# Softmax denominators moved from the weights into the matrix they are transposed with (hybrid trunk, attention layer)

**Profiler page.** The page is one execution under the profiler, slowest core; times in us unless marked ns, Lnnn a source line. Parts: engine busy times, 40 slices in busy tenths (PEclk is TensorE's granted clock), DMA queues, the critical chain, the costliest instruction groups (busy, mean ns, idle before and its releaser), DMA issues.

```text
span 1160.5 us, 14653 instructions
## 1 busy us (share of the span) xinstructions
PE 1059.0 (91%) x5590; PEld 664.0 (57%) x5590; DVE 559.9 (48%) x1319; ACT 291.0 (25%) x506; POOL 117.5 (10%) x163
## 2 busy tenths in 40 slices
PE   7999999998599989997799999998975999999973
PEld 6888888887233423432498987787852333333321
DVE  3863576546633323323856444426476333333337
ACT  3343312132112211213222333323421211111110
POOL 5010000000211111111000000000001111111110
PEclk9999999999899999998899999999997999999987
DMA  8364333287879999996522422221696899999934
GB/s 209 108 132 86 73 73 111 93 347 289 312 295 420 424 424 425 424 424 253 217 73 73 145 73 73 73 73 38 248 390 235 348 424 424 424 424 424 424 140 189
DMA packets 73335, 285.92 MB, mean 246 GB/s; under 512 B 10984, under 2 KB 27384, under 8 KB 47536
## 3 DMA queue, kind: packets, MB, share of 16 engines
q1 hardware_dynamic: 57520, 234.90, 53.6%
q10 hardware_dynamic: 4896, 31.46, 6.6%
q0 software_dynamic: 10848, 18.61, 4.7%
HBM read 281.77 MB, written 23.08 MB: 263 GB/s over the span
## 4 chain that ended last, share of the span: by engine, by line
PE 62%; DMA 16%; SPq 8%; DVE 7%; ACT 4%; issue 2%; ACTq 0%; POOL 0%; POOLq 0%; DVEq 0%
PE bank L1697 14%; PE bank L2032 13%; PE bank L1900 12%; DMA wgu<-in_w_up 11%; PE bank L1928 5%; SPq L448 5%; SPq L453 3%; PE bank L1920 2%; DMA y<-y_rows 2%; PE bank L1715 2%; PE bank L1888 2%; PE bank L1801 2%; DMA raw<-in_w_in_even 2%; PE bank L1786 1%; PE bank L1724 1%
## 5 line engine op out<-in xcount | busy, mean ns | idle before, releaser
L1900 PE MATMUL bank<-wgu,xgt 128*64 128x512 f32 x992 | 232.6, 608 | 20.5 <-DMA wgu<-in_w_up 17.1
L1900 PEld LDWEIGHTS bank<-wgu,xgt 128*64 128x64 f32 x992 | 77.9, 140 | 161.2 <-issue 151.0
L997 DVE TENSOR_TENSOR wl<-raw,wh 128x2048 fp32r<-128x2048 f32 x37 | 84.8, 2291 | 129.2 <-ACT wh L701 129.2
L1928 PE MATMUL bank<-wd,htt 128*64 128x512 f32 x496 | 116.9, 598 | 0.0
L701 ACT ACTIVATE wh<-raw 128x2048 fp32r<-128x2048 f32 x37 | 70.8, 1912 | 153.4 <-PE bank L1697 98.8
L1381 DVE TENSOR_TENSOR hh<-sg,bank 128x256 f32<-128x256 f32 x32 | 13.5, 421 | 162.7 <-ACT sg L852 162.7
L1386 DVE COPY yt<-bank 128x512 f32<-128x512 f32 x32 | 22.1, 692 | 138.3 <-PE bank L1928 138.3
L1928 PEld LDWEIGHTS bank<-wd,htt 128*64 128x64 f32 x496 | 33.8, 136 | 79.1 <-issue 79.1
L852 ACT ACTIVATE sg<-bank 128x256 f32<-128x256 f32 x32 | 12.3, 384 | 214.2 <-PE bank L1900 214.2
L2032 PE MATMUL bank<-xt_hi,wh 128*128 128x512 f32 x160 | 63.4, 396 | 0.6 <-DVE qg L1515 0.6
L2032 PE MATMUL bank<-xt_hi,wl 128*128 128x512 f32 x160 | 62.3, 390 | 0.0
(11 more groups left out here) (353 smaller groups left out, 1887.5 us busy)
## 6 DMA issues: line engine op xcount, KB each, us to landing
wgu<-in_w_gate SPq DMA_DIRECT2D x62, 1024.0 KB, 20.0
wgu<-in_w_up SPq DMA_DIRECT2D x62, 1024.0 KB, 22.9
wd<-in_w_down SPq DMA_DIRECT2D x36, 1024.0 KB, 24.3
wd<-in_w_down ACTq DMA_DIRECT2D x26, 1024.0 KB, 11.9
raw<-in_w_in_even SPq DMA_DIRECT2D x15, 1024.0 KB, 8.0
raw<-in_w_in_odd SPq DMA_DIRECT2D x28, 512.0 KB, 4.4
y<-y_rows SPq DMA_DIRECT2D x8, 1024.0 KB, 8.5
h<-in_x SPq DMA_DIRECT2D x8, 512.0 KB, 4.9
```

The source lines that it names most:

```text
L997: dve.tensor_tensor(wl[slot][:, :, :], raw_of(u, slot)[:, :, :], wh[slot][:, :, :], ALU.subtract)\
L1900: ins = pe.matmul(bank[2][B * b:B * (b + 1), :], xgt[:, k, B * b:B * (b + 1)], w, start=(k == 0), stop=(k == KT - 1))
L1928: ins = pe.matmul(bank[5 + n][B * b:B * (b + 1), :], htt[:, k, B * b:B * (b + 1)], w[:, n * 512:(n + 1) * 512], start=False, stop=(k == 1))
```

**Old kernel.**

| what | before |
|---|---|
| median of 3 runs | 1160.79 us (1159.74 to 1162.35) |
| the profiled execution: its time, and the span of its trace | 1162.35 us, 1160.5 us |
| TensorE matmul busy, of the span | 1059.0 us, 91% |
| VectorE busy | 559.9 us, 48% |
| ScalarE busy | 291.0 us, 25% |
| granted TensorE clock, mean over the span | 0.967 of full speed |
| 650 to 840 us: TensorE, VectorE, ScalarE busy | 186.56, 89.52, 64.70 us of 190 |

**Computes.**

```python
s = jnp.einsum('brhnqd,brhnkd->brhnqk', qb, kk) * (dh ** -0.5) + bias[:, None]
s = jnp.where(valid, s, -jnp.inf)
m = jnp.max(s, -1, keepdims=True)
p = jnp.exp(s - m)
den = jnp.sum(p, -1)
o = jnp.einsum('brhnqk,brhnkd->brhnqd', p, vv) / den[..., None]
...
wts = jax.nn.softmax(jnp.stack(lses, 0), axis=0)
y = jnp.einsum('gbth,gbthd->bthd', wts, jnp.stack(outs, 0))
return y.reshape(B, T, DIL_W).astype(x.dtype) @ w_out
```

**Change tried.** The weights are no longer divided. VectorE takes the reciprocal of the two row sums as before, but multiplies the identity matrix with it, which gives a diagonal matrix of 128x128 for each head (`dg`, two buffers a head). TensorE then multiplies each block of undivided weights with that diagonal in an ordinary float32 matmul, where it transposed divided weights with the identity. The stationary operand (the block of weights) and the number and shape of the TensorE instructions stay. The semaphore is renamed, the order of all work stays.

```diff
         z = Zone(20480 - 3 * KB, 3 * KB)
+        dg = [[z.take(f"dg{i}{b}", [P, P], f32) for b in range(2)] for i in range(2)]
         mm = z.take("mm", [P, 16, 2, 2], f32)
...
-            def divide(n):
+            def diagonals(n):
                 dve.wait_ge(p_ready, n + 1)
                 link(dve.reciprocal(rd[:, n, :], dn[:, n, :]))
-                lo = 0 if n % NT else P
                 for b in range(2):
-                    p = sc[n % 2][b][:, lo:T]
-                    ins = dve.tensor_scalar(p, p, rd[:, n, b:b + 1], None, ALU.mult)
-                ins.then_inc(pn_ready, 1)
+                    ins = dve.tensor_scalar(dg[n % 2][b][:, :], ident[:, :], rd[:, n, b:b + 1], None, ALU.mult)
+                ins.then_inc(dg_ready, 1)
...
             def weights_t(n):
                 t, st = n % NT, 4 + 2 * (n % 2)
-                pe.wait_ge(pn_ready, n + 1)
+                pe.wait_ge(dg_ready, n + 1)
                 for k in range(0 if t else 1, 4):
                     for b in range(2):
-                        ins = pe.transpose(bank[st + b][:, k * P:(k + 1) * P], sc[n % 2][b][:, k * P:(k + 1) * P],
-                                           ident[:, :])
+                        ins = pe.matmul(bank[st + b][:, k * P:(k + 1) * P], sc[n % 2][b][:, k * P:(k + 1) * P],
+                                        dg[n % 2][b][:, :], start=True, stop=True)
                 ins.then_inc(t_ready, 1)
```

More of the change, by code:

```diff
@@ L358, in trunk @@
             ("odd_weights_t", "odd_wt_act", "odd_wt_dve", "odd_heads_out"))
-        pn_ready, yh, yl = sem("odd_weights_divided"), sem("odd_y_hi"), sem("odd_y_lo")
+        dg_ready, yh, yl = sem("odd_diagonals"), sem("odd_y_hi"), sem("odd_y_lo")
         out_stored = sem("out_stored")
@@ L1576, in _ @@
                 if 6 <= m < 14:
-                    divide(m - 6)
+                    diagonals(m - 6)
                 if m in (10, 14):
@@ L1583, in _ @@
             biased(8)
-            divide(8)
+            diagonals(8)
             biased(9)
             keep_weights(8)
-            divide(9)
+            diagonals(9)
             biased(10)
             keep_weights(9)
-            divide(10)
+            diagonals(10)
             biased(11)
             keep_weights(10)
-            divide(11)
+            diagonals(11)
             split_unit(U_WOUT2, 0)
@@ L1596, in _ @@
             keep_weights(11)
-            divide(12)
+            diagonals(12)
             keep_odd(8, 0)
@@ L1600, in _ @@
             keep_weights(12)
-            divide(13)
+            diagonals(13)
             keep_odd(8, 1)
@@ L1604, in _ @@
             keep_weights(13)
-            divide(14)
+            diagonals(14)
             biased(15)
             keep_weights(14)
-            divide(15)
+            diagonals(15)
             heads_lo(2)
```

**After the run.** Run time went up by 0.78%.

| | before | changed |
|---|---|---|
| median (lowest to highest), 5 runs each | 1162.35 us (1159.74 to 1165.05) | 1170.38 us (1168.15 to 1175.60) |
| ratio, 95% interval | 1 | 1.0078 (1.0056 to 1.0098) |
| span of the trace | 1160.5 us | 1169.4 us |
| TensorE matmul busy, instructions | 1059.0 us, 5590 | 1073.6 us, 5710 |
| VectorE busy | 559.9 us | 555.0 us |

The account below looks back on a forecast made before the run. TensorE was taken to bound the kernel from 650 to 840 us; 0.56 us of waits and perhaps 0.4 us passed on made about 1.0 us, taken as 0.8 us because of the experts' weight waits: 1160.0 us, between 1157.9 and 1162.2 us.

Parts of the forecast that it names:

- TensorE's work would stay the same: Turning the blocks on TensorE: 120 instructions cost the same, 0.112 us apiece as matmuls against 0.117 us as transposes.
- The strongest way to the other side: Blocks among the projection's matmuls: matmuls or weight loads 0.05 us slower for each of 120, 1166.8 us; slower, chance 0.08.
- VectorE's lighter work would save about 1.0 us on the path: Attention: 0.56 us from TensorE's waits for the division, perhaps 0.4 us from delays passed on through ScalarE.
- The two waits for the division: TensorE's only waits for VectorE's division, 0.15 and 0.41 us: both should go, giving 0.56 us.
- the 0.4 us that was to be passed on to the waits for ScalarE's copies: Next step's biased scores come earlier, through exp shortening TensorE's later waits of 0.37 and 2.07 us: perhaps 0.4 us.
- VectorE's relief itself: Division on VectorE: 0.88 us becomes about 0.4 us, freeing 0.48 us a step, 7 to 8 us over 16 steps.
- the long wait of TensorE, 2.07 us for ScalarE's copy: Attention: stays for the most part, as a weight unit's conversion and split, left alone by the change, stand behind it.

**Why the prediction was wrong.**

**The main cause.** Each 128x128 block that was turned by one TensorE instruction as a transpose takes two as an ordinary float32 matmul, each about as long as the transpose (278 and 281 ns in the mean): 120 blocks, 240 instructions instead of 120, busy 30.1 us instead of 16.6 us, on the engine that is busy 98% of the attention stretch (from step 1 to the last 60 matmuls of the output projection), which went from 169.5 to 178.1 us. With only that done to the kernel before, division kept and matmuls with the identity in place of transposes, the time rose by a ratio of 1.0108 (1.0092 to 1.0125), no less than by the change itself. With the change kept but the operands in float32r, for which a matmul is one instruction, the ratio was 1.0004 (0.9989 to 1.0020). The change as made measured 1.0078 (1.0056 to 1.0098), about 9 us slower.

**That TensorE's work would stay the same, was wrong, and it is the step that failed.** The prediction compared eight transposes in 1.09 us with twenty ordinary float32 matmuls in 2.40 us and took both counts for operations of the source. The twenty are ten: the source line multiplies ten blocks for a head, 80 for the eight heads, and the trace of before has 160 instructions on it (durations are minimum, median and maximum in ns):

```profile
L1801 PE MATMUL bank<-v,pt x160: 270/275/275, 117.6 to 228.7; 128*128 128x129 f32 x80, 128*128 128x128 f32 x80
```

The 0.112 us were right for an instruction and half of the price of a matmul. With the count checked, the same rows give 120 x 0.112 = 13.4 us more; measured were 30.11 - 16.57 = 13.5 us.

The Trainium skill, "TensorE: Matmul & The Clock Gate", in its section "Terms", says that the transpose mode of trn2 is four times faster for FP32, which speaks against giving up the transpose. The trace agrees in direction and gives a factor of two for blocks of 128 columns: two instructions against one of the same length.

**The strongest way to the other side was named with too small a price.** It said that the ordinary matmuls, or their weight loads, might be slower than transposes by 0.05 us apiece, 6 us in all; a time more than 0.2% longer had a chance of 0.08. The way was right, a dearer operation on the bounding engine, but not how it comes about: the instructions are no slower, there are twice as many. The weight loads did get slower, 0.192 us against 0.140, but with float32r they were as slow and the loss was gone. A block costs 0.112 us more of TensorE work. In the stretch that made TensorE's line for the blocks 12.9 us busier, and the stretch 8.6 us longer: 2.7 us fell into its idle time, and an estimated 1.3 us came back from the clock.

**That VectorE's lighter work would save about 1.0 us on the path, came out near in size, but only one of its two parts is seen.** With the diagonals made and the transposes kept, the stretch was 0.7 us shorter; under twice the TensorE instructions the saving was 0.9 us (178.95 to 178.08 us), each from one pair of traces. The two waits for the division, 0.15 and 0.41 us, no longer show, as forecast. Of the 0.4 us that was to be passed on to the waits for ScalarE's copies, little is seen: 0.37 us became 0.26, and 2.07 became 2.16. VectorE's relief itself was overestimated, 7 to 8 us forecast and 13.59 - 7.73 = 5.9 us found on the lines of the division, because two overlapped scalings of the identity took 0.48 us and not 0.4, and the division of a step with fewer keys took 0.75 and not 0.88. Neither mattered: VectorE is busy about half of the stretch.

**That the long wait of TensorE, 2.07 us for ScalarE's copy, would stay, held without the second instruction only.** With the transposes kept it was 2.16 us; with 240 instructions it shrank to 0.60 us. The chain behind it, which holds the conversion and split of a weight unit (1.81 and 2.29 us in both kernels), kept its length: from the start of TensorE's scores to the end of the wait it took 12.8 us before (797.03 to 809.79) and 12.7 us in the changed kernel (803.36 to 816.06), and TensorE had more work of its own within it.

**The clock behind that wait had no term.** In the kernel before, TensorE runs at half clock (0.50, 1.2 GHz) for 3.39 us behind the 2.07 us, which made that step longer by an estimated 1.3 us; in the changed kernel, behind 0.60 us, the clock stays at 1.00. With the transposes kept the low clock stayed too, so the forecast lost nothing by it. But it is part of why 13.5 us of new TensorE work made the kernel only 9 us slower. A whole time can't tell such give-back from a gain elsewhere.

**What to carry to other kernels.**

A transpose with the identity looks like a matmul, but replacing it with an ordinary float32 matmul, to fold a scale in, doubled its instructions here: 30.1 us instead of 16.6 us. So a price per operation must be taken from rows whose count has first been divided by the operations that the source issues. Before work of a half-idle engine is folded into the bounding engine's, ask first what it costs there: here 5.9 us less on VectorE were worth 0.7 to 0.9 us of the attention stretch, and 13.5 us more on TensorE cost about 9. Even where a block stayed one instruction, in float32r, the whole time didn't change (ratio 1.0004). Where TensorE fills a long wait, look also at the granted clock behind it. And where data steer the work, as a router does, an experiment that alters the values is read only up to the point where they are used.

**What the runs showed of the hardware.**

For the 120 blocks, a float32 matmul is two TensorE instructions (240 in the trace), and a float32r matmul or a transpose of float32 is one (120). At 128 columns these instructions take nearly the same time, whatever the kind. One step of eight blocks, as transposes, in float32 and in float32r:

```profile
666.80 1.03 PE L2067 MATMUL bank<-ident,sc 128*128 128x128 f32 x8
```

```profile
666.07 1.95 PE L2066 MATMUL bank<-dg,sc 128*128 128x128 f32 x16
```

```profile
670.05 1.00 PE L2068 MATMUL bank<-dg,scr 128*128 128x128 f32 x8
```

Less the last one's latency of 0.27 us, that is 0.109, 0.112 and 0.104 us for each instruction behind the first.

At 512 columns it is otherwise, at a granted clock of 1.00, in the chain of the kernel before (residual rows, float32) and of the changed kernel (output projection, float32r; start us, us, line, count):

```profile
898.71 1.72 PE bank L1920 x4
```

```profile
844.15 13.85 PE bank L2099 x60
```

That is 0.43 us for an instruction of float32, so 0.86 us for a matmul of two (the source issues two matmuls where the trace has four instructions), against 0.23 us for one of float32r: a factor of 3.7, where blocks of 128 columns show 2. The Trainium skill, "FP8 and Floating Point Precision", in "TensorE Precision Notes", says that true FP32 takes four passes through the array, and that the reduced kind reads its operands truncated. If float32r is that reduced kind, which no run here shows, the ratio of 3.7 at 512 columns agrees with four passes; at 128 columns the ratio is 2 x 0.112 to 0.104 us, about 2, and why it is smaller there no run here separates.

TensorE's granted clock fell to half (0.50, 1.2 GHz) behind each of three waits of 2.07 to 2.16 us in the attention stretch, for 3.4 to 6.8 us, and stayed at 1.00 behind waits of 0.60 and 0.61 us. At half clock the projection's matmuls of 512 columns started 0.43 us apart, at full clock 0.23 us.
